# Norm of the convolution from attention step 9, w_out in three pieces, one PE branch from index to attention

## The chip, the cores and the metric

The kernel runs on one core of one Trainium2 chip. The metric is the device time of one execution in microseconds, the median of three runs. One further execution was taken with the hardware profiler; all rows below are of that one.

## What is computed

One layer of a streaming encoder on 1024 tokens of width 1024, float32. Two groups read one RMSNorm of x through a combined projection. Their outputs are concatenated, go through `w_out`, and a top-4-of-32 mixture of experts follows:

```python
hn = rmsnorm(h, norm_mix_g); proj = hn @ w_in
glu_val, glu_gate, q, k, v, qi, ki, wi = split(proj)
u = glu_val * sigmoid(glu_gate)
u = causal_depthwise_conv(u, conv_w, conv_b)            # 31 taps, 512 channels
u = silu(layernorm(u, conv_norm_g, conv_norm_b))        # over the 512 channels
a = dsa_attention(q, k, v, qi, ki, wi, positions)       # top-256 keys by an index score, 8 heads
h = h + concatenate([u, a]) @ w_out
h = h + moe_ffn(rmsnorm(h, norm_ffn_g), ...)
y = rmsnorm(h, norm_final_g)
```

## The kernel before

One instruction stream is written by hand for each engine; semaphores order them. The stages are: norm and transposes of x; projections of ki and qi; the index scores; a 32-step search of the 256th largest score of each row, with the GLU projections and the convolution of the first 128 channels beside it; v, k and q projections with rotation and transposes; attention; the product with `w_out` tile by tile, with norm and router; the experts (from about 800 us to the end). The positions given are causal by tile, so each `either(engine, flag, body)` runs its second body, `body(True)`; `either` (defined at the head) is `If(flag == 0): body(False); nop; If(flag == 1): body(True); nop`. PE has two of these: `index_products` and, after the GLU and the v, k, q projections, `attention`.

**Attention** has 32 steps (`STEPS`), four pairs of heads for each tile of 128 queries, from the last tile, with 1024 keys, down to the first, with 128 (`tile_of`, `keys_of`). At step i PE forms the logits of step i (L1652), turns the probabilities of step i-2 (L1666) and weighs the values of step i-3 (L1679). DVE takes the maxima of step i with the mask added (L1986) and normalises step i-1 (L1999). ACT copies the turned probabilities of step i-2 out of PSUM (L1493) and takes the exponentials of step i (L1503). From 512 keys down, logits i wait for the maxima of i-2, above that for those of i-1. Four buffers hold probabilities (`P_RING`).

**The convolution** of the second 128 channels is made of 31 products on ACT (L1411) and 30 accumulating DMAs of 512 KB from POOL (L1757) that add the products one by one into one accumulator. DMA k waits for DMA k-1 to land and for product k; product k waits for DMA k-4, since four buffers are used. 21 products past the first are issued before attention, and nine beside it (`second_rest`), one at every even step: steps 0, 2, ... 16. The other two groups of 128 channels are accumulated by DVE (L1940), 62 instructions of which 56 are issued beside the rotations and 6 beside attention steps 0 to 5.

**Its norm** hangs on the constant `STAT` (18). PE sums means and squares with a matrix of ones, eight instructions each (`conv_stat`, L1687), at the end of steps STAT+1, +3, +5, +7; before the first of them PE waits for the convolution of all four groups: `s_pconv`, `s_dconv` (the accumulating DMAs) and `s_conv`. DVE subtracts the mean (L2005) at STAT+2 and +4, copies the variance (L2038) at +6 and +8; ACT squares (L1512) at +3 and +6 and takes the root (L1534) at +9. From STAT+10 DVE takes one reciprocal of 128x1024 (L2011) and, one group a step for four steps, scales (L2013, L2014), four instructions each. Sigmoids (L1541, ACT) and the last products (L2058, DVE) come after attention.

**w_out** (4 MB, `wout`) lies on the bytes of the masks and of the product buffers. Its row block k of 128 rows (blocks 0 to 3 meet the convolution, 4 to 7 the attention) begins where the mask of tile k lies. SP loads it in one DMA (L1326) after all maxima and all accumulating DMAs. SP then waits for the whole convolution branch (`s_uo`), issues 22 parameter loads for router and norms, then x again. DVE waits for all 22 (L1042) before it adds the first tile's product and x (L1051). PE's loop over tiles: attention half of tile t (L838), transposes of h of tile t-1 (L816), convolution half of tile t (L847), router of t-1 (L827).

Of the kernel before, what the change touches and what calls it, by code (L numbers as in the profile page):

```python
# [17 lines left out]
P = 128  # L18
SEQ = 1024
D = 1024  # L20
KD = D // P
NT = SEQ // P
CHUNK_SHIFT = 6
C_CONV = 512
CC = C_CONV // P
TAPS = 31
PAD = TAPS - 1
HEADS = 8
# [3 lines left out]
PAIRS = HEADS // 2  # L32
# [20 lines left out]
CAP = 192  # L53
GMAX = CAP // 32
CONV_FIRST, CONV_PER_ROTATION = {False: 0, True: 4}, {False: (0, 0), True: (4, 3)}
CONV_BESIDE = {False: 4, True: 1}
SECOND_PRODUCTS = (1, 1, 2)
STEPS = NT * PAIRS
STAT = 18
P_RING = 4  # L60
GLU_AFTER_TALLY = [4, 8, 11, 15, 19, 22, 26, 29]
FIRST_PRODUCT_TALLY = 9
# [28 lines left out]
def build(nc, x, positions, norm_mix_g, w_in, idx_k_norm_g, idx_k_norm_b, conv_w, conv_b,  # L91
# [3 lines left out]
    with ctx:  # L95
# [6 lines left out]
        def sem(name):  # L102
            return ctx.enter_context(nc.semaphore(name))
# [20 lines left out]
        hnT = at(HNT, [KD, SEQ])  # L124
# [142 lines left out]
        s_csg = sem("conv_sigmoid")  # L267
        s_uo = sem("conv_branch_ready")
        s_ident = sem("identity_bf16")
        s_wout = sem("w_out_loaded")  # L270
        s_kis = sem("eps_ready")
        s_zero = sem("zero_rows_ready")
        s_zeroed = sem("spare_rows_zeroed")
# [43 lines left out]
        def rotated(i):  # L317

            return i - NT if i >= NT else None
# [480 lines left out]
        def moe_tensor(pe):  # L800
# [30 lines left out]
            for t in range(NT + 1):  # L831
                if t < NT:
                    if t >= 2:
                        pe.wait_ge(s_h2, t - 1)
                    pe.wait_ge(s_aT, NT)
                    for n in range(2):
                        for k in range(CC, KD):
                            nc.tensor.matmul(wo_banks(t)[:, n, :], mix(k, t), wout[:, k, 512 * n:512 * n + 512],  # L838
                                             start=(k == CC), stop=False)
                if t >= 1:  # L840
                    turn_h(t - 1)
                if t < NT:
                    if t % 4 == 0:
                        pe.wait_ge(s_uo, CC * (1 + t // 4))
                    for n in range(2):
                        for k in range(CC):
                            last = nc.tensor.matmul(wo_banks(t)[:, n, :], mix(k, t), wout[:, k, 512 * n:512 * n + 512],  # L847
                                                    start=False, stop=(k == CC - 1))
                    last.then_inc(s_wo, 1)
                if t >= 1:  # L850
                    router(t - 1)
# [422 lines left out]
        @block.sync  # L1274
        def _(sp):
            small = [
                (invf, consts[:, K_INV:K_INV + HALF_HD]),
                (bits.bitcast(F32), consts[:, K_BITS:K_COLS]),
                (posq_i, positions[0].rearrange("(t p) -> p t", p=P)),
                (pos_row, pos_row_src),  # L1280
                (lng, idx_k_norm_g[0].partition_broadcast(P)),
                (lnb, idx_k_norm_b[0].partition_broadcast(P)),
            ]
            conv_small = [
                (convb, conv_b[0].rearrange("(c p) -> p c", p=P)),
                (cng, conv_norm_g[0].rearrange("(c p) -> p c", p=P)),
                (cnb, conv_norm_b[0].rearrange("(c p) -> p c", p=P)),
                (convw[:, 0, :], conv_w[0, :, 0:P].rearrange("k p -> p k")),
                (convw[:, 1, :], conv_w[0, :, P:2 * P].rearrange("k p -> p k")),
                (convw[:, 2, :], conv_w[0, :, 2 * P:3 * P].rearrange("k p -> p k")),  # L1290
                (convw[:, 3, :], conv_w[0, :, 3 * P:4 * P].rearrange("k p -> p k")),
            ]
            sp.dma_start(ident, ident_src).then_inc(s_first, 16)
            with nc.allow_non_contiguous_dma(reason="a gain along partitions"):
                sp.dma_start(gmixT, norm_mix_g[0].rearrange("(k p) -> p k", p=P)).then_inc(s_first, 16)
            for t in range(NT):
                sp.dma_start(x_sb[:, t, :], x_t[t]).then_inc(s_xt[t], 16)
            sp.dma_start(wki, win[:, :, C_KI:C_KI + N_KI]).then_inc(s_w["ki"], 16)
            with nc.allow_non_contiguous_dma(reason="small parameters"):
                for dst, src in small:  # L1300
                    sp.dma_start(dst, src).then_inc(s_small, 16)
            sp.dma_start(wbuf[0], win[:, :, C_QI:C_QI + 512]).then_inc(s_w["qi"], 16)
            with nc.allow_non_contiguous_dma(reason="parameters of the convolution"):
                for dst, src in conv_small:
                    sp.dma_start(dst, src).then_inc(s_convp, 16)

            sp.wait_ge(s_zero, 1)
            for rows in (xn_dram, h_dram):
                sp.dma_start(rows[SEQ:SEQ + P, :], zero_rows).then_inc(s_zeroed, 16)
                sp.dma_start(rows[SEQ + P:SEQ + CAP, :], zero_rows[0:CAP - P]).then_inc(s_zeroed, 16)  # L1310

            sp.wait_ge(s_proj, U_QI)
            sp.wait_ge(s_zeroed, 64)
            sp.dma_start(wbuf[1], win[:, :, C_CONV:2 * C_CONV]).then_inc(s_w["gate"], 16)
            sp.wait_ge(s_proj, U_V)
            sp.dma_start(wbuf[0], win[:, :, 0:C_CONV]).then_inc(s_w["val"], 16)

            sp.wait_ge(s_idx, NT * HEADS)
            sp.dma_start(w_vkq[0], win[:, :, C_V:C_V + 512]).then_inc(s_w["v"], 16)
            sp.wait_ge(s_glu, 2 * CC)  # L1320
            sp.dma_start(w_vkq[1], win[:, :, C_K:C_K + 512]).then_inc(s_w["k"], 16)
            sp.dma_start(w_vkq[2], win[:, :, C_Q:C_Q + 512]).then_inc(s_w["q"], 16)

            sp.wait_ge(s_mx, NT * HEADS)
            sp.wait_ge(s_dconv, 16 * (TAPS - 1))
            sp.dma_start(wout, w_out[0].rearrange("(k p) n -> p k n", p=P)).then_inc(s_wout, 16)  # L1326
            moe_sync(sp)

        @block.scalar
        def _(act):  # L1330
# [153 lines left out]
            def attention(causal):  # L1484
# [30 lines left out]
                for i in range(STEPS + 5):  # L1515
                    if i >= 4 and i % PAIRS == 3 and i // PAIRS >= 1:
                        t = tile_of(i - PAIRS)
                        act.wait_ge(s_pv, i // PAIRS * PAIRS)
                        nc.scalar.activation(aT[:, :, t * P:t * P + P], ps[:, 6, :].rearrange("p (a b) -> p a b", b=P), ACT.Copy
                                             ).then_inc(s_aT, 1)  # L1520
                    if 2 <= i < STEPS + 2:
                        copy_turned(i - 2)
                    if i < STEPS:
                        exponentials(i)
                    if i % 2 == 0:
                        next(second_rest, None)
                    if i == STAT + 3:
                        squares(0)
                    if i == STAT + 6:
                        squares(1)  # L1530
                    if i == STAT + 9:
                        act.wait_ge(s_cve, 2)
                        flat_std = lrstd.rearrange("p a b -> p (a b)")
                        nc.scalar.activation(flat_std, flat_std, ACT.Sqrt, bias=eps).then_inc(s_cstd, 1)  # L1534
# [10 lines left out]
        def _(pe):  # L1545
# [61 lines left out]
                            if n == len(parts) - 1:  # L1607
                                mm.then_inc(s_idx, 1)

            either(pe, causal_flag, index_products)  # L1610

            pe.wait_ge(s_w["gate"], 16)
            pe.wait_ge(s_w["val"], 16)
            pe.wait_ge(s_raw, U_V)
            pe.wait_ge(s_relu, NT * HEADS)
            for i in range(2 * CC):
                m, n = i // 2, i % 2
                if i >= 2:
                    pe.wait_ge(s_gluc, 2 * (i - 1))
                for w, bank in ((wbuf[1], 4 + i % 2), (wbuf[0], i % 2)):  # L1620
                    for k in range(KD):
                        last = nc.tensor.matmul(ps[:, bank, :], w[:, k, m * P:m * P + P],  # L1622
                                                hnT[:, k, 512 * n:512 * n + 512], start=(k == 0), stop=(k == KD - 1))
                last.then_inc(s_glu, 1)
            pe.wait_ge(s_gluc, 4 * CC)
            for i in range(3 * NT + 2):
                if i % NT == 0 and i < 3 * NT:
                    pe.wait_ge(s_w["vkq"[i // NT]], 16)
                if i < 3 * NT:
                    project(U_V + i, i % NT, w_vkq[i // NT], 512)  # L1630
                if i >= 2 and rotated(i - 2) is not None:
                    r = rotated(i - 2)
                    pe.wait_ge(s_rotB, r + 1)
                    turn4(J_K + r, lambda a: rot[r % 2][:, a * P:a * P + P])
            pe.wait_ge(s_ident, 1)

            def attention(causal):

# [73 lines left out]
                        pe.wait_ge(s_cve, 1)  # L1712
                        conv_stat(1, True)

            either(pe, causal_flag, attention)
            moe_tensor(pe)

        @block.gpsimd
# [385 lines left out]
```

## Time and profile before

| | us |
|---|---|
| median of 3 runs | 2405.58 (2404.03 to 2406.16) |
| profiled execution | 2405.2 |
| its span, first to last instruction | 2403.4 |
| PE busy | 2267.3 (94%) |
| DVE busy | 1180.7 (49%) |
| ACT busy | 579.4 (24%) |
| POOL busy | 564.3 (23%) |

What bounds the kernel in a stage is read from the chain that ended last; the shares of busy time are averages over stages of different kinds. Timeline rows give start and duration in us, engine and line, the operation with the sizes out<-in, how many were merged, and in brackets the idle time before with what ended it. A granted clock of 1.00 is TensorE's 2.4 GHz, 0.50 is 1.2 GHz.

### The profile page before, as it was taken

The numbers are of one execution on the slowest core, as the hardware profiler recorded it, in microseconds if no ns is written. First come the engines' busy times: TensorE is split into PE (matmuls) and PEld (weight loads), VectorE is DVE, ScalarE is ACT, GpSimd is POOL, SyncE is SP. The second block draws the span as 40 slices with busy tenths as digits, with TensorE's granted clock in tenths as the row PEclk, the third lists the DMA queues.
The fourth block names the chain that finished last, engine by engine and source line by source line (L and its number), as shares of the span: only waits on it lengthen the run. The fifth ranks groups of instructions, "written<-read, shape, count | busy, mean of one in ns | idle before, by whom it ended". The sixth has DMA issues, their size and how long they took to land.

```text
span 2403.4 us, 39001 instructions
## 1 busy us (share of the span) xinstructions
PE 2267.3 (94%) x15618; PEld 1917.9 (80%) x15618; DVE 1180.7 (49%) x2973; ACT 579.4 (24%) x1221; POOL 564.3 (23%) x532
## 2 busy tenths in 40 slices
PE   7899999889698899999999999999999999999992
PEld 5434444465354898999999999999999999999992
DVE  6499999865534445334333433433334333343333
ACT  4268812386311111111111111111111111111112
POOL 0003512210000233323322322323223222232310
PEclk9899999899799899999999999999999999999996
DMA  6110105531421998898998988879879788796833
GB/s 184 36 36 1 71 0 88 94 59 25 143 98 73 360 363 297 307 326 304 314 311 290 319 302 308 313 270 321 288 271 326 265 305 302 254 329 241 296 129 150
DMA packets 237983, 526.84 MB, mean 219 GB/s; under 512 B 35200, under 2 KB 39680, under 8 KB 237760
## 3 DMA queue, kind: packets, MB, share of 16 engines
q1 hardware_dynamic: 207888, 449.07, 53.9%
q0 software_dynamic: 29904, 75.14, 10.8%
q8 instruction: 130, 2.13, 0.4%
q14 instruction: 61, 0.50, 0.1%
HBM read 474.48 MB, written 33.95 MB: 212 GB/s over the span
## 4 chain that ended last, share of the span: by engine, by line
PE 86%; DVE 9%; ACT 3%; issue 2%; DMA 1%; DVEq 0%; SPq 0%; ACTq 0%
PE ps L917 42%; PE ps L925 21%; PE ps L1566 7%; PE ps L1622 5%; PE ps L838 2%; PE ps L847 2%; DVE arena L1865 2%; PE ps L1652 1%; PE ps L1666 1%; PE ps L881 1%; PE ps L1679 1%; PE ps L1687 1%; ACT arena L1493 1%; DMA arena<-in_w_out 1%; DVE arena L1261 1%
## 5 line engine op out<-in xcount | busy, mean ns | idle before, releaser
L917 PE MATMUL ps<-arena 128*128 128x128 f32 (+8 forms) x8192 | 1032.6, 288 | 3.9 <-issue 3.9
L917 PEld LDWEIGHTS ps<-arena 128*128 128x128 f32 x8192 | 1015.7, 191 | 9.2 <-issue 4.0
L925 PE MATMUL ps<-arena 128*128 128x128 f32 (+8 forms) x4096 | 508.9, 286 | 0.0
L925 PEld LDWEIGHTS ps<-arena 128*128 128x128 f32 x4096 | 505.9, 191 | 0.0
L1160 DVE TENSOR_SCALAR arena<-ps,arena 128x128 f32<-128x128 f32 (+8 forms) x256 | 93.8, 367 | 560.7 <-PE ps L917 560.5
L684 POOL DMA_INDIRECT h_scratch<-arena x151 | 162.9, 1079 | 828.4 <-DVE arena L1151 797.7
L752 ACT ACTIVATE arena<-arena 128x128 f32<-128x128 f32 (+8 forms) x256 | 82.6, 323 | 957.3 <-DVE arena L1160 957.3
L1566 PE MATMUL ps<-arena 128*128 128x512 f32 (+1 forms) x640 | 239.5, 532 | 3.7 <-DVE arena L297 2.5
L1144 DVE STREAM_TRANSPOSE arena<-arena 128x320 f32<-128x320 f32 (+2 forms) x128 | 62.7, 491 | 338.2 <-ACT arena L761 337.6
L666 POOL DMA_INDIRECT arena<-xn_scratch,arena x151 | 144.7, 958 | 326.1 <-DVE arena L1002 228.4
L1566 PEld LDWEIGHTS ps<-arena 128*128 128x128 f32 x640 | 110.5, 192 | 118.2 <-issue 112.9
L676 POOL DMA_INDIRECT arena<-h_scratch,arena x151 | 146.4, 970 | 197.9 <-DMA h_scratch<-arena 161.3
L761 ACT ACTIVATE arena<-ps,arena 128x128 f32<-128x128 f32 (+8 forms) x256 | 94.0, 380 | 398.7 <-PE ps L925 398.7
L1622 PE MATMUL ps<-arena 128*128 128x512 f32 x256 | 111.8, 599 | 3.7 <-ACT arena L1423 3.7
L1622 PEld LDWEIGHTS ps<-arena 128*128 128x128 f32 x256 | 49.2, 193 | 66.2 <-issue 66.2
L1880 DVE TENSOR_SCALAR_CACHE_REDUCE arena<-arena 128x384 bf16<-128x384 f32 (+4 forms) x130 | 98.8, 816 | 1.2
L1166 DVE TENSOR_TENSOR arena<-arena 128x128 f32<-128x128 f32 (+8 forms) x256 | 79.2, 309 | 31.3 <-ACT arena L752 2.4
L1162 DVE TENSOR_SCALAR arena<-ps,arena 128x128 f32<-128x128 f32 (+8 forms) x256 | 91.6, 358 | 0.0
L1106 DVE STREAM_TRANSPOSE arena<-arena 128x256 f32<-128x256 f32 x151 | 82.7, 609 | 13.3 <-DMA arena<-xn_scratch,arena 13.3
L1168 DVE SCALAR_TENSOR_TENSOR arena<-arena 128x128 f32<-128x128 f32 (+8 forms) x256 | 79.2, 309 | 8.9
L1757 POOL DMA_DIRECT2D arena<-arena x30 | 36.5, 1218 | 191.8 <-ACT arena L1411 101.1
L1740 POOL TENSOR_TENSOR arena<-arena 128x1024 f32<-128x1024 f32 x30 | 60.7, 2024 | 63.9 <-ACT arena L1397 40.9
(283 smaller groups left out, 1758.0 us busy)
## 6 DMA issues: line engine op xcount, KB each, us to landing
arena<-in_w_gate_up SPq DMA_DIRECT2D x126, 2048.0 KB, 14.6
arena<-in_w_down SPq DMA_DIRECT2D x32, 4096.0 KB, 16.0
arena<-arena POOLq DMA_DIRECT2D x30, 512.0 KB, 5.0
arena<-in_w_in SPq DMA_DIRECT2D x6, 2048.0 KB, 8.1
arena<-in_x SPq DMA_DIRECT2D x16, 512.0 KB, 6.3
xn_scratch<-arena SPq DMA_DIRECT2D x9, 512.0 KB, 2.6
h_scratch<-arena SPq DMA_DIRECT2D x9, 512.0 KB, 3.6
arena<-in_w_out SPq DMA_DIRECT2D x1, 4096.0 KB, 12.9
```

Source lines behind the costliest of these rows:

```text
L666: nc.gpsimd.indirect_dma_start(xg[:, i, :], None, x_quarters, bass.IndirectOffsetOnAxis(slot_idx[it.slot][:, i:i + 1], 0)).then_inc(s_gat, 16)
L676: nc.gpsimd.indirect_dma_start(h_rows[:, i, :], None, h_quarters, bass.IndirectOffsetOnAxis(slot_idx[it.slot][:, i:i + 1], 0)).then_inc(s_ ...
L684: nc.gpsimd.indirect_dma_start(h_quarters, bass.IndirectOffsetOnAxis(slot_idx[it.slot][:, i:i + 1], 0), h_rows[:, i, :], None).then_inc(s_ ...
L761: nc.scalar.activation(yT[:, f % 4, 0:it.width], ps[:, 3 + f % 4, 0:it.width], ACT.Identity, bias=biasdT[:, f, place]).then_inc(s_yT, 1)
L917: last = nc.tensor.matmul(ps[:, j % 3, a * CAP:a * CAP + w], w_gu[j // 4][:, k, a, c:c + P], xgT[:, k, 0:w], start=(k == 0), stop=(k == KD ...
L925: return nc.tensor.matmul(ps[:, 3 + f % 4, 0:w], w_dn[it.down][:, k, P * f:P * f + P], hT[:, k, 0:w], start=(k == 0), stop=(k == FJ - 1))
L1106: V.transpose(xgT[:, :, 32 * i:32 * i + 32], xg[:, i, :].rearrange("p (b j) -> p j b", j=KD)).then_inc(s_xgT, 1)
L1160: V.tensor_scalar(gmin[:, 0:w], ps[:, j % 3, 0:w], biasT[:, j, place], LIMIT, ALU.add, ALU.min).then_inc(s_glm, 1)
L1162: V.tensor_scalar(umin[:, 0:w], ps[:, j % 3, CAP:CAP + w], biasT[:, FJ + j, place], LIMIT + 1.0, ALU.add, ALU.min).then_inc(s_glm, 1)
L1566: last = nc.tensor.matmul(ps[:, u % 2, 0:n], hnT[:, k, t * P:t * P + P], w[:, k, 0:n], start=(k == 0), stop=(k == KD - 1))
L1622: last = nc.tensor.matmul(ps[:, bank, :], w[:, k, m * P:m * P + P], hnT[:, k, 512 * n:512 * n + 512], start=(k == 0), stop=(k == KD - 1))
L1880: V.tensor_scalar((ranks.bitcast(BF16), selg)[t % 2][:, 0:w], score[:, t, 0:w], bits[:, t:t + 1], None, ALU.is_lt, ALU.add, accum_out=coun ...
```

## The change

`STAT` goes from 18 to 9, and the nine products of `second_rest` are issued at every step, 0 to 8, so that the norm of the convolution is spread from step 9 on. `CONV_BESIDE` changes only for positions that are not causal. `w_out` is loaded in three DMAs: rows of the attention half when the masks of tiles 7 to 4 have been read, blocks 1 to 3 when tiles 3 to 1 have, block 0 at the end; PE waits for the last two only ahead of the convolution half, and takes its blocks in falling order. On PE, index products, projections and attention stand in one body of one branch; the instructions of the projections are thus there twice in the program.

```diff
-CONV_BESIDE = {False: 4, True: 1}
+CONV_BESIDE = {False: 7, True: 1}
-STAT = 18
+STAT = 9
...
@@ moe_tensor
                     if t % 4 == 0:
                         pe.wait_ge(s_uo, CC * (1 + t // 4))
+                    if t == 0:
+                        pe.wait_ge(s_woutc, 32)
                     for n in range(2):
-                        for k in range(CC):
+                        for k in reversed(range(CC)):
                             last = nc.tensor.matmul(wo_banks(t)[:, n, :], mix(k, t), wout[:, k, 512 * n:512 * n + 512],
-                                                    start=False, stop=(k == CC - 1))
+                                                    start=False, stop=(k == 0))
...
@@ SP
-            sp.wait_ge(s_mx, NT * HEADS)
+            wout_src = w_out[0].rearrange("(k p) n -> p k n", p=P)
+            sp.wait_ge(s_mx, 2 * PAIRS * (NT - CC))
             sp.wait_ge(s_dconv, 16 * (TAPS - 1))
-            sp.dma_start(wout, w_out[0].rearrange("(k p) n -> p k n", p=P)).then_inc(s_wout, 16)
+            sp.dma_start(wout[:, CC:KD, :], wout_src[:, CC:KD, :]).then_inc(s_wout, 16)
+            sp.wait_ge(s_mx, 2 * PAIRS * (NT - 1))
+            sp.dma_start(wout[:, 1:CC, :], wout_src[:, 1:CC, :]).then_inc(s_woutc, 16)
+            sp.wait_ge(s_mx, 2 * PAIRS * NT)
+            sp.dma_start(wout[:, 0:1, :], wout_src[:, 0:1, :]).then_inc(s_woutc, 16)
...
@@ ACT, attention
-                    if i % 2 == 0:
-                        next(second_rest, None)
+                    next(second_rest, None)
...
@@ PE
-            either(pe, causal_flag, index_products)
-            (GLU and v, k, q projections)
+            def projections():
+                (the same GLU and v, k, q projections)
...
-            either(pe, causal_flag, attention)
+            def index_to_attention(causal):
+                index_products(causal)
+                projections()
+                attention(causal)
+
+            either(pe, causal_flag, index_to_attention)
```

## Rows read from the trace of the kernel before

**Rows 1.** The page's part 4: share of the span by line.
```profile
PE ps L917 42%; PE ps L925 21%; PE ps L1566 7%; PE ps L1622 5%; PE ps L838 2%; PE ps L847 2%; DVE arena L1865 2%; PE ps L1652 1%; PE ps L1666 1%; PE ps L881 1%; PE ps L1679 1%; PE ps L1687 1%; ACT arena L1493 1%; DMA arena<-in_w_out 1%; DVE arena L1261 1%
```

**Rows 2.** The chain in order of time, 455 to 640 us: start, us, what.
```profile
458.45 2.25 issue
...
605.00 6.56 DVE arena L2011
...
621.63 12.87 DMA arena<-in_w_out
```

**Rows 3.** Timeline of POOL, 440 to 640 us: accumulating DMAs 15, 23, 24, 30.
```profile
442.00 1.20 POOL L1757 DMA_DIRECT2D arena<-arena  x1 [4.47 <-ACT arena L1411]
...
489.61 1.37 POOL L1757 DMA_DIRECT2D arena<-arena  x1 [4.37 <-DMA arena<-arena]
495.78 1.30 POOL L1757 DMA_DIRECT2D arena<-arena  x1 [4.80 <-DMA arena<-arena]
...
557.46 1.20 POOL L1757 DMA_DIRECT2D arena<-arena  x1 [8.19 <-ACT arena L1411]
```

**Rows 4.** Line L1757, all 30 accumulating DMAs of POOL.
```profile
DMA to landing us min/median/max: 5.0/5.0/6.7
```

**Rows 5.** Timeline of ACT, 455 to 650 us: product of step 8, last copy.
```profile
515.70 1.14 ACT L1411 ACTIVATE arena<-arena 128x1024 f32<-128x1024 f32 x1
...
627.01 0.60 ACT L1519 ACTIVATE arena<-ps 128x512 f32<-128x512 f32 x1 [0.79 <-PE ps L1679]
```

**Rows 6.** Timeline of PE, 455 to 700 us.
```profile
524.09 1.75 PE L1679 MATMUL ps<-arena 128*64 128x128 f32 x28
525.77 1.56 PE L1652 MATMUL ps<-arena 64*128 64x512 f32 x8
...
563.03 1.13 PE L1652 MATMUL ps<-arena 64*128 64x512 f32 x4
...
566.14 3.70 PE L1687 MATMUL ps<-arena 128*128 128x512 f32 x8
...
589.11 0.88 PE L1666 MATMUL ps<-arena 128*128 128x128 f32 x6
...
601.45 0.49 PE L1652 MATMUL ps<-arena 64*128 64x128 f32 x4
...
603.05 0.49 PE L1652 MATMUL ps<-arena 64*128 64x128 f32 x4
...
625.83 1.13 PE L1679 MATMUL ps<-arena 128*64 128x128 f32 x8
634.55 5.73 PE L838 MATMUL ps<-arena 128*128 128x512 f32 x7 [7.59 <-DMA arena<-in_w_out]
...
657.71 1.04 PE L816 MATMUL ps<-arena 128*128 128x128 f32 x8
```

**Rows 7.** Timeline of DVE, 455 to 680 us.
```profile
565.91 0.88 DVE L1999 TENSOR_SCALAR arena<-arena 128x512 f32<-128x512 f32 x2
570.82 0.56 DVE L1986 CUSTOM_DVE_ANT_0 arena<-ps,arena 128x384 f32<-128x384 f32 x1 [4.03 <-PE ps L1652]
...
572.17 0.88 DVE L1999 TENSOR_SCALAR arena<-arena 128x512 f32<-128x512 f32 x2
...
613.96 0.28 DVE L1986 CUSTOM_DVE_ANT_0 arena<-ps,arena 128x128 f32<-128x128 f32 x1
...
650.48 0.43 DVE L1042 TENSOR_TENSOR arena<-arena 128x256 f32<-128x256 f32 x1 [15.26 <-DMA arena<-in_norm_final_g]
...
652.08 1.22 DVE L1051 TENSOR_TENSOR arena<-ps,arena 128x1024 f32<-128x1024 f32 x1 [0.56 <-DMA arena<-in_x]
```

**Rows 8.** Stretches: length, busy us of PE, PEld, DVE, ACT, POOL, PE clock, DMA share, GB/s.
```profile
627.00:634.50 7.50, 0.00 (x0) 0.00 (x0) 4.46 (x7) 6.72 (x10) 0.00 (x0) 0.50 0.92 372
634.50:641.00 6.50, 6.45 (x10) 2.78 (x11) 0.72 (x2) 0.00 (x0) 0.00 (x0) 0.61 0.14 14
```

**Rows 9.** The page's part 6: a DMA of 512 KB, median us to landing.
```profile
arena<-in_x SPq DMA_DIRECT2D x16, 512.0 KB, 6.3
```

More of the change, by code:

```diff
@@ L269, in build @@
         s_ident = sem("identity_bf16")
-        s_wout = sem("w_out_loaded")
+        s_wout = sem("w_out_of_attention_loaded")
+        s_woutc = sem("w_out_of_convolution_loaded")
         s_kis = sem("eps_ready")
@@ L1608, in index_products @@
                                 mm.then_inc(s_idx, 1)
-            either(pe, causal_flag, index_products)
[L1612 to L1634, printed above, removed]
@@ L1635, in _ @@
-            pe.wait_ge(s_ident, 1)
+            def projections():
+                pe.wait_ge(s_w["gate"], 16)
+                pe.wait_ge(s_w["val"], 16)
+                pe.wait_ge(s_raw, U_V)
+                pe.wait_ge(s_relu, NT * HEADS)
+                for i in range(2 * CC):
+                    m, n = i // 2, i % 2
+                    if i >= 2:
+                        pe.wait_ge(s_gluc, 2 * (i - 1))
+                    for w, bank in ((wbuf[1], 4 + i % 2), (wbuf[0], i % 2)):
+                        for k in range(KD):
+                            last = nc.tensor.matmul(ps[:, bank, :], w[:, k, m * P:m * P + P],
+                                                    hnT[:, k, 512 * n:512 * n + 512], start=(k == 0), stop=(k == KD - 1))
+                    last.then_inc(s_glu, 1)
+                pe.wait_ge(s_gluc, 4 * CC)
+                for i in range(3 * NT + 2):
+                    if i % NT == 0 and i < 3 * NT:
+                        pe.wait_ge(s_w["vkq"[i // NT]], 16)
+                    if i < 3 * NT:
+                        project(U_V + i, i % NT, w_vkq[i // NT], 512)
+                    if i >= 2 and rotated(i - 2) is not None:
+                        r = rotated(i - 2)
+                        pe.wait_ge(s_rotB, r + 1)
+                        turn4(J_K + r, lambda a: rot[r % 2][:, a * P:a * P + P])
+                pe.wait_ge(s_ident, 1)
```

## The prediction

> **What bounds the kernel.** I read the page's chain by line first: the experts (L917, L925) hold 63% of the span and the change touches none of it [rows 1]. So everything is decided between the entry of attention and the first tiles behind w_out. There I read the chain in order of time, and then each engine's timeline, step by step. The reader should see four places. At the entry 2.25 us are "issue", with nothing waited for [rows 2]. In steps 3 to 19 PE is nearly always busy. At the end the reciprocal (6.56 us) is on the chain, and last the load of w_out, 12.87 us, for which PE sits idle 7.59 us [rows 2, 6]. A fourth place is on no chain: the accumulating DMAs on POOL. DMAs 15 to 24 start between 442.00 and 495.78, nine intervals with a mean of 5.98 us, and the releaser at the end is the DMA before; 25 to 30 wait for products of ACT, as the last row shows [rows 3]. POOL is thus bound by its own DMAs up to number 24, and slack appears only after it.
>
> **One branch on PE.** It removes the entry of attention: at most 2.25 us [rows 2], say 2.1, at least 0, since the index part keeps its branch. The Trainium skill ("Runtime: NRT & Kernel Launch", Instruction fetch mechanics) says that a taken branch whose target is outside the fetched window makes the engine wait for a fetch; the 2.25 us of issue agree. What the change wins here is lost again at the next wait, below.
>
> **Products at every step.** They are the same nine instructions of 1.14 us [rows 5], now one a step. In PE's timeline the steps with a product last no longer than those of the same width without, so I cost them at nothing; the cover is ACT's idle time in such a step, and without it the cost is up to 1.14 us in each of the four added steps. The place of product 30 is step 8, where product 26 was: 515.70, or 513.6 with the branch gone [rows 5]. It needs DMA 26 landed.
>
> **The wait for the accumulating DMAs.** This is the step on which the sum rests. PE's first statistic moves from the end of step 19 (566.14) to the end of step 10, that is to the end of the values at 524.09 + 1.75 = 525.8, less 2.1 for the branch: 523.7 [rows 6]. Before, DMA 30 started at 557.46, and had landed by 566.14. After, DMAs 25 to 30 no longer wait for ACT but follow each other as 15 to 24 do. From 495.5 for DMA 24, six intervals more give the start of DMA 30, and a seventh its landing as seen by a waiter. The interval is 5.57 us at its shortest (4.37 + 1.20) and 5.98 in the mean [rows 3]: 495.5 + 39.0 = 534.5, or 495.5 + 41.9 = 537.4. I take 536. PE stands still from 523.7 to 536, for 12 us, and all of attention behind it, because the statistic stands in PE's order ahead of logits 11, and DVE and ACT have at most one more step of work. A landing takes 5.0 us in the median and 6.7 at most [rows 4]; with two as slow as that more than the mean already holds, 539. The 2.1 us of the branch lengthen this wait and bring nothing.
>
> The Trainium skill ("DMA: Bandwidth & Descriptors", Anatomy of one DMA) fits a DMA from GpSimd with 2.0 us plus its bytes at 436 GB/s. For 512 KB that is an estimate of 3.2 us; with the issue of 1.2 us the interval would be 4.4 us and PE's wait 3 us instead of 12. The trace differs, with 5.6 to 6.0 us, and it decides.
>
> **The clock behind the wait.** After PE's idle 7.59 us the granted clock is 0.50, and the next product's first seven instructions take 5.73 us, against 3.70 us for eight of the same size at full clock [rows 6, 8]. So the first statistic takes some 6.2 us instead of 3.7: PE reaches logits 11 at 542.2, where it was at 525.77. That is 16.4 us late; with no loss of clock 13.9.
>
> **Steps 11 to 27.** From logits 11 to logits 28 the kernel before takes 601.45 - 525.77 = 75.7 us, with four statistics in it [rows 6]. Of these the first has gone ahead (-3.7), and about 1 us of small waits before the last two may go, as steps are longer where they now stand. ACT's squares lie in steps that PE makes longer by a statistic: nothing. The root moves to step 18 and is over when DVE is at the reciprocal, within 1 us either way.
>
> **Reciprocal and scaling on DVE** go from steps 28 to 31 to steps 19 to 22. In the terms of the trace before: DVE has normalised step 18 at 565.91 + 0.88 = 566.8. The reciprocal then takes 6.56 us and four scaling instructions 613.96 - 611.56 = 2.4 us [rows 2, 7]: 575.8. A step of 384 keys costs DVE 573.05 - 570.82 = 2.2 us by itself, with scaling 4.6 [rows 7]: steps 20 to 22 end at 589.6, and the normalising of step 22 at 591.8. PE then turns step 22. Undisturbed it would do that at 589.11, less the three statistics that the kernel before has between logits 19 (563.03) and there, 11.4 us with a small wait: 577.7 [rows 6]. So the move costs 14 us here, not less than 10 (if PE's lead in buffers is larger than I count), and up to 17 when the clock falls in PE's gap of 7 us; I take 15.
>
> **The tail** in turn loses this work. Logits 28 to the end of PE's last values took 625.83 + 1.13 - 601.45 = 25.5 us [rows 6]. Undisturbed: three steps of 1.6 to 1.9 us (601.45 to 603.05 was 1.6), 1 us of logits and maxima, and from the last maxima, 621.63, to the end 5.3 us: 11.5 us [rows 2, 6]. Gain 14. The move of this part is therefore worth nothing, +1 us.
>
> Sum up to the end of attention: +16.4 (wait and clock) - 3.7 - 1 + 15 - 14 = **+12.7 us**.
>
> **w_out.** Two of its pieces are loaded under attention. The last, 512 KB, starts at the last maxima; a DMA of that size takes 6.3 us [rows 9], and PE needs it only behind 6.9 us of the attention half, so it is hidden (if not, up to 2 us). PE starts 6.9 us earlier, counted from ACT's last copy (627.61): before it waited until 634.55 [rows 5, 6]. But not all of this counts. SP's queue behind w_out is unchanged: the convolution branch must be complete, then 22 parameter loads, then x; DVE's first add begins at 652.08, 24.5 us after ACT's last copy, and it was released by these loads [rows 7]. PE does two attention halves and one convolution half, 20.7 to 23.5 us, then waits for that add at 24.5 + 1.2 = 25.7; before it turned h at 30.1 by the same count (657.7) [rows 6]. So the gain is 30.1 - 25.7 = **4.3 us**, 6.9 at most, 1.5 if the clock falls in the new wait.
>
> Total: +12.7 - 4.3 = +8.4 on 2405.2, the profiled execution's own time, which is 0.4 below the median: 2413.6 to 2414. **I predict 2414 us.**
>
> **Rivals.**
> 1. DVE's idle time takes up reciprocal and scaling: the loss at steps 19 to 22 is 4 us instead of 15, and all 6.9 us of w_out arrive. For it: DVE has idle time in every one of these steps, 4.03 us in one [rows 7]. Against it: the wait of 6.56 us is in one piece, and PE's lead is less than two steps. 2414 - 11 = 2403, and 2400 with the w_out gain in full.
> 2. Faster than before: the accumulating DMAs are through before PE asks for them, so that PE doesn't wait. That needs seven intervals of 4.0 us instead of 5.6 to 6.0; it decides from DMA 30's landing before 523.7. Then 16.4 is replaced by 3.7 - 2.1 = 1.6: 2405.6 + 1.6 - 3.7 - 1 + 15 - 14 - 4.3 = 2399. Against it: every interval up to DMA 24.
> 3. The three pieces don't do what they are meant for: PE's early start is spent in waiting for the parameter loads with the clock at half, and the late scaling steps run at half clock: no gain from w_out, loss of 17 at steps 19 to 22: 2420.
> 4. In a chain without other traffic POOL's issue of a DMA overlaps with the landing of the one before, and an interval is its idle part alone, 4.37 us [rows 3]: DMA 30 has landed at 495.5 + 30.6 = 526.1, PE waits 2.4 us and keeps its clock: 2414 - 9.6 - 2.5 = 2402. The rule of the Trainium skill's DMA page, above, would come near this.
>
> **How the numbers follow.** Forecast 0.64, rival 1 0.12, rival 2 0.08, rival 3 0.13, rival 4 0.03. The forecast's own bounds: wait -1.5 to +3, clock -2.5 to 0, DVE -5 to +2, w_out -2.6 to +2.8, so some 2406 to 2419. The range takes in rival 1 and most of 3: 2401 to 2421. About 0.2% (4.8 us) is what a measurement can tell from no change: faster is below 2400.8 (rival 2, a part of 1), within it lie most of rival 1, rival 4 and the forecast's lower tail. Faster 0.13, same 0.19, slower 0.68.
>
> **What would show it.** Right: in the profile after, the first L1687 group stands near 536 us with an idle of about 12 us released by the accumulating DMA; L1757 has 30 starts with no ACT releaser in the last six; L2011 near 580 to 590 us with an idle PE beside it; the step of 128 keys takes under 2 us; SP has three w_out rows; L838 starts within 1 us of ACT's last L1519, and L816 waits for L1051. Wrong: no idle before the first L1687 (then rival 2), PE busy beside L2011 (rival 1), or a first L838 that still waits for a DMA. Attention would begin later than 459 us if the branch was not the cause of the 2.25 us; that alone changes nothing in the sum.

## The result, and the profile after

The changed kernel takes 2409.80 us (median of 17 runs, 2408.04 to 2413.46), the kernel before 2405.39 (17 runs, 2402.78 to 2407.10): a ratio of 1.0019, 95% interval 1.0012 to 1.0025. It is slower by 4.4 us, 0.19%: by the bound of 0.2% that the prediction had set, this counts as no change, but the interval doesn't reach 1, so a small loss is real. The profiled execution took 2408.13 us, with a span of 2406.3.

The page's chain by line shows the one row that matters by what is missing: the load of w_out is gone, and a load of x has come in its place.

```profile
PE ps L920 42%; PE ps L928 21%; PE ps L1573 7%; PE ps L1629 5%; DVE arena L1877 2%; PE ps L850 2%; PE ps L839 2%; PE ps L1659 1%; PE ps L1686 1%; PE ps L1673 1%; PE ps L884 1%; PE ps L1694 1%; DVE arena L1264 1%; DMA arena<-in_x 1%; ACT arena L1501 1%
```

Line numbers have moved: L1659 logits, L1673 turning, L1686 values, L1694 statistics, L839 and L850 the two halves of the product with w_out, L817 turning of h. PE's timeline, 455 to 680 us, answers to [rows 6]:

```profile
458.08 3.67 PE L1659 MATMUL ps<-arena 64*128 64x512 f32 x8 [1.63 <-issue]
...
520.43 1.75 PE L1686 MATMUL ps<-arena 128*64 128x128 f32 x28
531.62 6.14 PE L1694 MATMUL ps<-arena 128*128 128x512 f32 x8 [9.44 <-issue]
537.70 1.56 PE L1659 MATMUL ps<-arena 64*128 64x512 f32 x8
...
602.74 1.97 PE L1673 MATMUL ps<-arena 128*128 128x128 f32 x8 [5.58 <-DVE arena L2011]
...
623.93 0.49 PE L1659 MATMUL ps<-arena 64*128 64x128 f32 x4
...
631.98 0.88 PE L1686 MATMUL ps<-arena 128*64 128x128 f32 x8
633.64 7.10 PE L839 MATMUL ps<-arena 128*128 128x512 f32 x16 [0.79 <-ACT arena L1527]
...
659.28 1.81 PE L817 MATMUL ps<-arena 128*128 128x128 f32 x8 [4.80 <-DVE arena L1054]
660.88 8.03 PE L850 MATMUL ps<-arena 128*128 128x512 f32 x16
```

The reader is to see four idle times. PE is ready for its first statistic at 522.2 and starts it at 531.62, with no releaser in the row (it says issue). The timeline of POOL, which answers to [rows 3], gives the likely one: DMA 30 is issued at 526.49, a landing takes 5.0 us in the median (5.0 to 6.2), and that is 531.5. The experiments e3, e9 and e10 test it.

```profile
492.81 1.21 POOL L1769 DMA_DIRECT2D arena<-arena  x1 [4.36 <-DMA arena<-arena]
498.37 1.48 POOL L1769 DMA_DIRECT2D arena<-arena  x1 [4.35 <-DMA arena<-arena]
...
520.96 1.20 POOL L1769 DMA_DIRECT2D arena<-arena  x1 [4.34 <-DMA arena<-arena]
526.49 1.20 POOL L1769 DMA_DIRECT2D arena<-arena  x1 [4.33 <-DMA arena<-arena]
```

These are DMAs 24, 25, 29 and 30; each waits for the one before and none for ACT. The second idle time, 5.58 us at 602.74, stands beside DVE's reciprocal of 128x1024 (591.90 to 598.44) and the scaling behind it. The third is the one of 0.79 us before L839, where 7.59 us stood before. The fourth, 4.80 us before L817, is new: PE waits for the first h. The windows (columns as in [rows 8]) show what the first and the last do to the clock:

```profile
521.00:531.00 10.00, 1.18 (x22) 0.94 (x18) 0.73 (x2) 2.51 (x6) 2.36 (x2) 0.77 0.61 105
531.00:538.00 7.00, 6.38 (x10) 2.68 (x12) 0.00 (x0) 0.00 (x0) 0.00 (x0) 0.60 0.00 0
...
660.00:669.00 9.00, 9.00 (x25) 4.60 (x24) 2.67 (x11) 2.89 (x5) 0.00 (x0) 0.84 0.72 203
```

On the way the two kernels compare so:

| | before | after | later by |
|---|---|---|---|
| logits 0 | 460.69 | 458.08 | -2.6 |
| logits 11 | 525.77 | 537.70 | +11.9 |
| logits 19 | 563.03 | 588.23 | +25.2 |
| logits 28 | 601.45 | 623.93 | +22.5 |
| end of PE's last values | 626.96 | 632.86 | +5.9 |
| h of the first tile turned | 657.71 | 659.28 | +1.6 |
| first product of the expert part (L957, L960) | 785.35 | 788.66 | +3.3 |
| span | 2403.4 | 2406.3 | +2.9 |

### The profile page after: what moved, and what is told of

Same layout as the page of the kernel before. It is cut to its first block, busy times and chain, and to the rows that moved or that the text cites. A ratio compares the mean times of both kernels' runs of the same rounds, so it can differ in the third digit from the quotient of the medians.

```text
span 2406.3 us, 39003 instructions
## 1 busy us (share of the span) xinstructions
PE 2268.7 (94%) x15618; PEld 1918.6 (80%) x15618; DVE 1179.1 (49%) x2973; ACT 578.6 (24%) x1221; POOL 563.2 (23%) x532
## 4 chain that ended last, share of the span: by engine, by line
PE 85%; DVE 9%; issue 2%; ACT 2%; DMA 1%; SPq 0%; DVEq 0%; ACTq 0%
PE ps L920 42%; PE ps L928 21%; PE ps L1573 7%; PE ps L1629 5%; DVE arena L1877 2%; PE ps L850 2%; PE ps L839 2%; PE ps L1659 1%; PE ps L1686 1%; PE ps L1673 1%; PE ps L884 1%; PE ps L1694 1%; DVE arena L1264 1%; DMA arena<-in_x 1%; ACT arena L1501 1%
## 5 line engine op out<-in xcount | busy, mean ns | idle before, releaser
L1998 DVE CUSTOM_DVE_ANT_0 arena<-ps,arena 128x1024 f32<-128x1024 f32 (+7 forms) x64 | 46.0, 755 | 61.0 <-PE ps L1659 60.8
```

## The experiments

All are timed beside the kernel before on the same chip. Dates are of their profiled executions; "experts at" is the start of the first product of the expert part (785.35 before, 788.66 after). From there to the end the profiled executions of before, of after and of e1, e2, e4, e5, e7 and e10 take 1617.5 to 1618.1 us, so that this date carries the comparison. In e6, e8, e9 and e11 this rest takes 1618.8 to 1619.4, so the total gains up to 1.9 us less than their date.

**e1: the norm back at step 18.**

```diff
-STAT = 9
+STAT = 18
```

> The changed kernel with STAT back at 18; products at every step, three w_out pieces and the one branch stay. If the loss comes from the first statistic's wait for the accumulating DMAs at step 10, it goes: 2405.4 less 2.1 (branch, no longer eaten by the wait) less 2.6 to 4.3 (w_out) gives 2399 to 2401. If the loss comes from the doubled program or from the pieces of w_out, it stays near 2409.

Measured: 2399.28 us, ratio 0.9976 (0.9967 to 0.9986); experts at 781.29. As expected: everything that the change brings besides the moved norm makes the kernel faster, by 5.6 us. The loss, and with it the whole sign of the result, comes from the place of the norm.

**e2: the norm from step 12.**

```diff
-STAT = 9
+STAT = 12
```

> The changed kernel with STAT 12: PE comes to the first statistic at the end of step 13, about 537 us, and DMA 30 lands at about 531.5, so nothing is waited for. If the wait is the cause, 9.4 us of idle and 2.5 of slow clock go: 2398, give or take 1.5. If it is the reciprocal and scaling within the attention steps (now steps 22 to 25) that cost, the time stays within 2 us of 2409.8.

Measured: 2399.45, ratio 0.9979 (0.9970 to 0.9988); experts at 778.81. The idle time before the first statistic and its slow clock are gone, the reciprocal's is still there (the same two places in PE's timeline of e2):

```profile
536.29 3.70 PE L1694 MATMUL ps<-arena 128*128 128x512 f32 x8
...
597.19 1.54 PE L1673 MATMUL ps<-arena 128*128 128x128 f32 x6 [5.37 <-DVE arena L2011]
```

**e3: four taps fewer.** The output lacks four taps of the second 128 channels. The expert part then becomes longer (L921, the first product of an expert, has 8704 instructions instead of 8192, two items of 256 more), which fits tokens being routed otherwise; the total time thus says nothing and the run is read by its dates in attention.

```diff
+SECOND_TAPS = 27
-                for k in range(1 + already, TAPS):        # second_products
+                for k in range(1 + already, SECOND_TAPS):
-            for k in range(1, TAPS):                      # POOL
+            for k in range(1, SECOND_TAPS):
-                        pe.wait_ge(s_dconv, 16 * (TAPS - 1))
+                        pe.wait_ge(s_dconv, 16 * (SECOND_TAPS - 1))
```

> The changed kernel, STAT 9, with the last four taps of the second 128 channels left out (26 products and accumulating DMAs instead of 30), so the chain of DMAs ends about 22 us earlier, before PE asks for it, and all else stays where it is. If the wait for these DMAs holds PE at step 10: 2409.8 - 9.4 - 2.5 = 2398. If PE is held there by something else (the convolution on DVE, the means), the time stays.

Measured: 2549.32 us (ratio 1.0601, 1.0587 to 1.0616), for the reason given. With STAT at 9 as in the change, PE goes straight on, since the last DMA was issued at 505.24:

```profile
521.13 1.75 PE L1687 MATMUL ps<-arena 128*64 128x128 f32 x28
522.81 3.70 PE L1695 MATMUL ps<-arena 128*128 128x512 f32 x8
...
620.76 7.10 PE L840 MATMUL ps<-arena 128*128 128x512 f32 x16 [0.79 <-ACT arena L1528]
```

The product with w_out starts at 620.76 instead of 633.64, and the experts at 775.89 instead of 788.66: 12.8 us. What e3 takes away ahead of step 10 is the end of the chain of DMAs and four products on ACT; in the changed kernel the last of these products ends at 513.2, 9 us before PE asks. So it is the wait for the chain that holds PE there. The expectation in its total (2398) could not be met, because I had overlooked that the routing hangs on the convolution; in dates it is met, 12.8 against 11.9. The 12.9 us up to w_out are the wait (9.4), its slow clock (2.4) and 1.6 of a second fall of the clock in step 16, which the changed kernel has and e3 has not (see steps 11 to 27 below); 0.6 go off, since PE came later to the end of step 10.

**e4: w_out in one piece again.**

```diff
-            sp.wait_ge(s_mx, 2 * PAIRS * (NT - CC))
+            sp.wait_ge(s_mx, NT * HEADS)
             sp.wait_ge(s_dconv, 16 * (TAPS - 1))
-            sp.dma_start(wout[:, CC:KD, :], wout_src[:, CC:KD, :]).then_inc(s_wout, 16)
...
+            sp.dma_start(wout, w_out[0].rearrange("(k p) n -> p k n", p=P)).then_inc(s_wout, 16)
```

> The changed kernel with w_out again in one DMA after the last maxima. PE starts the product with w_out about 9 us later than 633.6, but loses its wait for the router's parameters and the slow clock behind it: 2409.8 + 4 to 7 = 2414 to 2417 if the sum of the prediction holds. If the parameter loads hide the whole gain of the pieces, 2410 to 2411.

Measured: 2415.32, ratio 1.0040 (1.0027 to 1.0054); experts at 797.39. Of the 8.7 us in that date 2.6 stem from step 10, ahead of w_out: in this execution the chain of DMAs ended later, and PE's wait at step 10 was longer.

```profile
534.22 6.12 PE L1687 MATMUL ps<-arena 128*128 128x512 f32 x8 [11.16 <-issue]
...
646.40 9.80 PE L839 MATMUL ps<-arena 128*128 128x512 f32 x16 [10.98 <-DMA arena<-in_w_out]
```

So the pieces are worth 6.1 us here by the dates and 5.5 by the medians. PE's wait for the load is longer here than in the kernel before (10.98 us against 7.59), as the end of attention is shorter. No run changes the pieces alone with the norm at 18; there the pieces and the products at every step together bring 1.9 us by the dates (e5 to e1, below).

**e5: the branch alone,** on the kernel before.

```diff
-            either(pe, causal_flag, index_products)
-            (projections)
-            either(pe, causal_flag, attention)
+            def index_to_attention(causal):
+                index_products(causal)
+                projections()
+                attention(causal)
+            either(pe, causal_flag, index_to_attention)
```

> The kernel before with nothing but the one PE branch from index to attention. If the 2.25 us of issue at the entry of attention are the branch, logits 0 start about 2.1 us earlier and the time is 2403 (2.0 us less), since in the kernel before no wait of a fixed date lies behind it. If the issue time has another cause, no change.

Measured: 2402.54, ratio 0.9986 (0.9977 to 0.9995); experts at 783.14, 2.2 earlier than before. Logits 0 start at 458.64:

```profile
458.64 3.26 PE L1652 MATMUL ps<-arena 64*128 64x512 f32 x8 [1.64 <-issue]
```

As expected. From e5 to e1 (pieces of w_out and products at every step) another 1.9 us go by the dates.

**e6: x first (STAT 12).** SP loads x before it waits for the convolution branch, DVE waits for the parameters after its first add.

```diff
+                sp.wait_ge(s_pv, STEPS)
+                for t in range(3):
+                    sp.dma_start(x_again[t], x_t[t]).then_inc(s_xr[t], 16)
                 sp.wait_ge(s_uo, 2 * CC)
                 (22 parameter loads)
-            for t in range(3):
-                sp.dma_start(x_again[t], x_t[t]).then_inc(s_xr[t], 16)
...
-            dve.wait_ge(s_par, 16 * N_PAR)
-            V.tensor_tensor(w_rt, w_rt, gain_cols..., ALU.mult).then_inc(s_wrt, 1)
             for t in range(NT):
                 (add of product and x).then_inc(s_h2, 1)
                 dve.wait_ge(s_h2, t + 1)
+                if t == 0:
+                    dve.wait_ge(s_par, 16 * N_PAR)
+                    V.tensor_tensor(w_rt, w_rt, gain_cols..., ALU.mult).then_inc(s_wrt, 1)
...
```

> STAT 12, and SP issues the three loads of x before the wait for the convolution branch and the 22 parameter loads; DVE waits for the parameters only after its first add. If the parameter loads hold back the gain of w_out, PE's idle of 4.75 us ahead of the first turning of h goes, and the slow clock behind it (about 1.5 us): 2399.4 - 6.2 = 2393. If something else holds that add (the product itself, the convolution branch), the time stays at 2399.

Measured: 2392.61, ratio 0.9951 (0.9939 to 0.9963). DVE's first add is now released by PE, and the parameters by themselves come 10 us later (DVE's timeline of e6):

```profile
636.65 1.23 DVE L1049 TENSOR_TENSOR arena<-ps,arena 128x1024 f32<-128x1024 f32 x1 [6.53 <-PE ps L850]
646.17 0.43 DVE L1054 TENSOR_TENSOR arena<-arena 128x256 f32<-128x256 f32 x1 [8.30 <-DMA arena<-in_norm_final_g]
```

6.8 us less than e2 by the medians, 6.2 expected: the parameter loads held back what the pieces of w_out had won.

**e7: no root and no reciprocal (STAT 12).**

```diff
-                        nc.scalar.activation(flat_std, flat_std, ACT.Sqrt, bias=eps).then_inc(s_cstd, 1)
+                        nc.scalar.activation(flat_std, flat_std, ACT.Ln, bias=eps).then_inc(s_cstd, 1)
+                        act.wait_ge(s_cstd, 1)
+                        nc.scalar.activation(flat_std, flat_std, ACT.Exp, scale=-0.5).then_inc(s_cstd, 1)
...
-                    link(V.reciprocal(flat_std, flat_std))
```

> STAT 12, and instead of the root on ACT and the reciprocal of 128x1024 on DVE (6.54 us) ACT takes the logarithm of variance + eps and then exp(-x/2), two instructions of about 1.15 us with their table loads. If the reciprocal is what holds DVE and through it PE (5.37 us idle at step 24), 4 to 6 us go: 2394 to 2395. If the eight scaling groups alone are the bound there, or ACT's table loads take the place, less than 2 us.

Measured: 2396.52, ratio 0.9963 (0.9950 to 0.9976); the product with w_out starts at 620.26 instead of 623.23 in e2. 3 us instead of 4 to 6: with the 6.54 us of the reciprocal gone, ACT's table load, logarithm, second table load and exponential take 4.8 us in one piece and are the next to hold PE:

```profile
591.38 0.90 PE L1675 MATMUL ps<-arena 128*128 128x128 f32 x6 [2.68 <-ACT arena L1501]
...
603.29 0.70 PE L1675 MATMUL ps<-arena 128*128 128x128 f32 x4 [1.27 <-DVE arena L2013]
607.26 0.70 PE L1675 MATMUL ps<-arena 128*128 128x128 f32 x4 [1.83 <-DVE arena L2013]
```

**e8: e6 and e7 together.**

> The two edits of e6 and e7 together on STAT 12. They lie in different stretches (steps 22 to 26; the tiles behind w_out), so their gains add: 2388 if each brings what its expectation says. If one only moves time into the other, it is the better one of the two.

Measured: 2389.72, ratio 0.9930 (0.9917 to 0.9943). The gains add, within what can be told: e2 2399.45, less 6.8, less 2.9, is 2389.7.

**e9 and e10: STAT 10 and 11,** nothing else changed.

> The changed kernel with STAT 10. PE comes to the first statistic at the end of step 11, about 527 us; the accumulating DMAs end at a fixed date, 531 to 534, whatever PE does. If that date is the bound: 5 us of idle instead of 9.4, with 1 to 2.5 us of slow clock, so 2404 to 2406, between STAT 9 (2409.8) and STAT 12 (2399.4). If the cost were one of position (norm beside wide steps), it would be within 1 us of STAT 9.

> The changed kernel with STAT 11. PE comes to the first statistic at about 531.5 us, as the last accumulating DMA lands (531 to 534): 0 to 2.5 us of idle, so 2399 to 2402. Here the wait should turn from deciding to nothing.

Measured: STAT 10 2404.10, ratio 0.9995 (0.9986 to 1.0004), experts at 783.09; STAT 11 2395.57, ratio 0.9961 (0.9947 to 0.9974), experts at 777.73. The first statistic in e9, and in e10:

```profile
532.69 6.11 PE L1694 MATMUL ps<-arena 128*128 128x512 f32 x8 [4.57 <-issue]
```
```profile
535.02 3.70 PE L1694 MATMUL ps<-arena 128*128 128x512 f32 x8
```

With STAT 9, 10, 11 and 12 the idle time before it is 9.4, 4.6, 0 and 0 us, and the ratio to before is 1.0019, 0.9995, 0.9961, 0.9979; at 18 it is 0.9976. A position that costs by itself would not fall by one step's length and then stop. The intervals at 11, 12 and 18 overlap: beyond the wait, these times don't show that an earlier norm gains anything. In e9 the idle time of 4.57 us, too, is followed by a slow clock (6.11 us for the statistic, 3.70 in e10). At 11 the statistic comes almost at the landing: DMA 30 was issued at 529.46 in that execution. STAT 11 came out below the 2399 to 2402 that had been expected.

**e11: STAT 11, e6, e7, and one scaling group a step.**

```diff
-STAT = 12
+STAT = 11
...
-                        if i % 2:
-                            yield
+                        yield
```

> The kernel of e8 with STAT 11 and one scaling group in each of eight steps instead of two in each of four. DVE then has 1.2 us more in each of steps 21 to 28 in place of 2.4 us in each of steps 22 to 25. If DVE's scaling bounds those four steps (idle of PE of 1.3 and 1.8 us released by the normalising), 1 to 2 us go against e8: 2388. If PE's lead already takes it up, no change within 1 us.

Measured: 2383.84, ratio 0.9912 (0.9898 to 0.9926); experts at 764.93. It is faster than both kernels, by 21 us against before and 26 against after. The step from e8 is 5.9 us by the medians and 5.0 by the dates (experts at 769.90 in e8), not 1 to 2. But e11 changes two things against e8, and the rows don't give the excess to the scaling. PE's waits that the normalising released, in e8 and then in e11 (all but some of 0.3 us and less):

```profile
603.34 0.70 PE L1676 MATMUL ps<-arena 128*128 128x128 f32 x4 [1.30 <-DVE arena L2014]
...
607.31 0.70 PE L1676 MATMUL ps<-arena 128*128 128x128 f32 x4 [1.83 <-DVE arena L2014]
```
```profile
596.25 0.88 PE L1676 MATMUL ps<-arena 128*128 128x128 f32 x6 [0.40 <-DVE arena L2014]
...
599.10 0.70 PE L1676 MATMUL ps<-arena 128*128 128x128 f32 x4 [0.54 <-DVE arena L2014]
...
601.88 0.70 PE L1676 MATMUL ps<-arena 128*128 128x128 f32 x4 [0.65 <-DVE arena L2014]
...
604.67 1.11 PE L1676 MATMUL ps<-arena 128*128 128x128 f32 x4 [0.46 <-DVE arena L2014]
```

In all they fall from 3.5 to 2.4 us: 1.1 us, which is what had been expected of one group a step. Another 1.55 us is a wait for ACT behind its squares. It stands in both kernels looked at with STAT 12 (e2 and e8) and in neither with STAT 11 (e10 and e11), so it goes with STAT:

```profile
574.73 1.09 PE L1689 MATMUL ps<-arena 128*64 128x128 f32 x16 [1.55 <-ACT arena L1528]
```

A wait of 1.15 us for ACT behind the exponential is gone too, and 0.9 us of slow clock. What one group a step brings by itself was not measured.

## Why the prediction was right, and where it was not

2414 us had been forecast, slower by 8.4; measured were 2409.8, slower by 4.4, inside the range of 2401 to 2421. Slower by over 0.2% had been given a chance of 0.68; it is slower by 0.19%, and so what came is the case "within it", which had 0.19. The mechanism on which the sign rests was right; the date of the wait, the tail and w_out were mis-sized, and two errors within steps 11 to 27 made up for each other.

- **The wait for the accumulating DMAs** stands where it had been placed, at the end of step 10, and e3, e9 and e2 show that it alone turns the sign. Its date is the term that was mis-sized: 536 was forecast for its end, 531.6 came. The forecast lay between two sums, one with the shortest interval (534.5) and one with the mean of DMAs 15 to 24 in one execution (537.4), and both began at DMA 24 at 495.5. In the changed kernel DMA 24 was issued at 492.81, the six intervals after it took 33.7 us, 5.61 each, and the last landing 5.0 and not a seventh interval. In the execution of before two of the nine intervals lasted 6.8. Single long ones occur in each kernel: the last DMA was issued at 526.49 in the changed kernel, 529.08 in e4 and 529.96 in e1. Most intervals of the kernel before lie at 5.53 to 5.58, and the lower end should have been worked out with these from the last point that both versions share, DMA 15. The wait itself was 9.4 us instead of 12 and not shorter still, because PE came 1.5 us earlier than forecast, at 522.2.
- **The clock behind the wait**: 6.14 us for the first statistic, 6.2 forecast.
- **Steps 11 to 27 with the reciprocal and the scaling**: logits 11 to logits 28 took 86.2 us instead of 75.7, +10.5. The forecast was -3.7 - 1 + 15 = +10.3. That it fits is in part luck. ACT's squares had been put at nothing, since they lie in steps that a statistic makes longer. But the second four squares (step 15) hold back the copy that PE needs in step 16 (ACT's row, then PE's, with the clock at 0.50 from 575 to 577):

```profile
570.52 2.18 ACT L1520 ACTIVATE arena<-arena 128x512 f32<-128x512 f32 x4
```
```profile
573.33 0.74 PE L1673 MATMUL ps<-arena 128*128 128x128 f32 x5 [2.01 <-ACT arena L1501]
573.99 2.29 PE L1686 MATMUL ps<-arena 128*64 128x128 f32 x20
576.22 4.35 PE L1694 MATMUL ps<-arena 128*128 128x512 f32 x8
```

Such waits take 0.67 us in the steps around it, and the two groups behind it 1.31 and 3.70 us at full clock, as they do in e3 behind the same wait of 2.01 us. From logits 11 to 19 PE lost 2.4 us in all (50.5 us instead of 37.3, of which three statistics explain 10.9), where the forecast had nothing. From logits 19 to 28 it lost 12.9 us (35.7 us instead of 38.4, which had held 15.6 of statistics with their small waits), where the forecast had 15 for DVE; 1.95 of them stand as a wait for ACT in step 19, behind the root. So what DVE costs was put 2 us too high, and what ACT costs 2 us too low. The reciprocal starts at 591.90, just past the 580 to 590 that had been given as its sign.
- **The tail**: 632.86 - 623.93 = 8.9 us, forecast 11.5, so 16.6 us were won there instead of 14. PE was at full clock through it, which the drain read from the slow clock of before did not have.
- Up to the end of attention +5.9 instead of +12.7: 4.5 from the wait, 2.6 from the tail, the rest rounding.
- **w_out**: the first h was turned 1.6 us later than before, behind an attention 5.9 later: 4.3 us won, as forecast and for the reason given (e6 shows it). But the clock then fell in the new wait of 4.8 us, and the convolution half of the second tile took 8.03 instead of 7.03 us and the turning 1.81 instead of 1.04. This had been set as the lower bound, 1.5, and not as the value taken; measured 2.6. The two errors, 6.8 and 1.7 in opposite directions, give the 5.1 us by which the expert part was forecast too late (+8.4 against +3.3); the medians differ by 4.2.
- **One branch**: 2.2 us at the entry, and nothing in the end while the wait stands; both as forecast (e5 has it whole, 2.2 in the dates). Logits 0 start 2.6 us earlier and not 2.2, as PE came to the entry 0.5 earlier.
- **Products at every step** cost nothing: steps 4 to 8 last as before.
- Rival 1 (DVE's idle time takes up the norm) is out: by the sum above steps 19 to 27 lost 12.9 us, not 4. Rival 2 (no wait) is out at STAT 9. The nearest runs to it are e2 and e10, with the norm three and two steps later: 2399 had been worked out for it, and 2399.45 (STAT 12) and 2395.57 (STAT 11) were measured. Rival 3 is true for the clock in the new wait only: w_out brought 2.6 us, not nothing. Rival 4, with intervals of 4.37 us, is out. The rule on DMAs from GpSimd that stood beside it ("DMA: Bandwidth & Descriptors" of the Trainium skill, Anatomy of one DMA; an estimate of 3.2 us for 512 KB) doesn't hold for these accumulating ones between places in SBUF: 5.0 us to landing, 5.53 from one to the next.

## What to carry to other kernels

A chain of transfers that waits only for itself ends at its own date: with products at every step the last one was issued between 526.5 and 530.0 us, wherever the norm stood. Before a consumer is moved forward, that date has to be worked out from the last point both versions share, and the consumer in an in-order engine belongs behind it: two steps too early turn a kernel 9.5 us faster than before (STAT 11) into one 4.4 slower. A gain at the start of a stage is real only up to the next queue, here small parameter loads ahead of x. Work put beside another engine's waits has its price on both sides: here 2 us of squares on ACT, counted as free, held a copy back and PE with it. And a total that fits does not show that its terms do.

## What was not expected of the hardware

The last piece of w_out, 512 KB, landed in 3.4 us, where x tiles of the same size take 6.3 in the median [rows 9]; the piece was alone in its queue and the first x tiles were issued behind 22 small loads, but what makes the difference was not tried. The chain of accumulating DMAs has a period of 5.53 to 5.58 us, broken in each execution by a few longer intervals. One of 6.4 to 7.0 us stands between DMAs 13 and 14 in the changed kernel (430.41 to 437.14) and in all of e1 to e11; in the kernel before these two are 5.54 apart. As e5 has it too, it comes with the one PE branch, as far as a single execution of the kernel before can tell. Others stand at varying places. What makes them long was not tried. And one wait can be followed by a slow clock or not: behind PE's 2.01 us in step 16 the clock fell to 0.50 in the changed kernel and stayed at 1.00 in e3.
